# One mixer's query and key up-projections computed turned, on one Trainium2 core

## The chip, the cores and the metric

The kernel runs on one core of a Trainium2 chip. The metric is the device time of one execution in microseconds (us). TensorE (PE in the profile) multiplies, VectorE (DVE) and ScalarE (ACT) work elementwise, GpSimd (POOL) does small elementwise work and starts some DMAs, and SyncE (SP) starts the weight loads. Matmul results land in eight accumulator banks, from which VectorE and ScalarE take them out.

## The reference

Two layers of a hybrid encoder over 256 tokens of width 1024. Each layer has three token mixers A, B and C on one normalised input, cross-attention into 256 memory tokens, and a channel mixer (dense in layer 0, experts in layer 1). Everything is float32. The change is in mixer C, a latent attention with 8 heads:

```python
cq, ckv = rms_norm(cq, q_norm), rms_norm(ckv, kv_norm)        # (S, 384), (S, 256)
q = (cq @ w_uq).reshape(B, S, 8, 64 + 32)                     # plain part, rotary part
q_nope, q_rope = q[..., :64], apply_rope(q[..., 64:], cos, sin)
kv = (ckv @ w_ukv).reshape(B, S, 8, 64 + 64)
k_nope, vc = kv[..., :64], kv[..., 64:]
k_rope = apply_rope(kr, cos, sin)                             # one for all heads
s = (einsum(q_nope, k_nope) + einsum(q_rope, k_rope)) * 96 ** -0.5   # chunk mask, softmax, @ vc
```

## The kernel before

**Weights.** All weights stream through six raw slots, one load (a unit) each. A unit is cut into pieces of up to 1024 columns by row blocks (`plan`, `Columns`). Each piece is split in two: ScalarE copies the high part into `whi` (L560), VectorE subtracts it from the raw value into `wlo` (L563). There are four piece slots; a slot can be refilled once TensorE has counted the piece as used (`piece_used`). Each product is made three times: high x high, high x low, low x high. ScalarE and VectorE run their splits at places written out by hand among their other work: `sp_.upto(l, name, b, k)` splits every piece up to number k + 1 of that block. Nothing else orders the engines than these three hand-written sequences and the semaphores.

**Products.** `linear` (L2044, L2054, L2064) keeps 128 tokens stationary and streams up to 512 weight columns, so its result has tokens on the partitions. `linear_turned` (L2087), used in the cross-attention, keeps 128 weight columns stationary and streams 256 tokens, so its result comes out turned, features on the partitions. In mixer C the queries UQ (768 columns, in blocks of 512 and 256, 3 row blocks) and the keys and values UKV (1024 columns in two blocks, 2 row blocks) are made by `linear`, two token tiles each.

**Mixer C around the change.** The results are taken out into `qC`, `kC` (per token, 8 heads x 96) and `vC`, tile 0 by ScalarE (L1698), tile 1 by VectorE (L2534). GpSimd applies the rotary turn in place (L1503 to L1507) and copies the one rotary key to all heads (L1518). Attention needs features on the partitions: TensorE transposes 16 times for the keys (TK, one head and token tile each) and 16 times for the queries (TQ) (L2117), and ScalarE (L1728) and VectorE (L2632) take each four out into `kCT` and `qCT`, [96 rows, 8 heads, 256 tokens]. Then come the scores (L2139).

**Order on TensorE** in each layer: gate block GA; UQ; UKV; B's scores of tile 0; the first piece of YA; B's scores of tile 1; the rest of YA 0 and the first piece of YA 1; TK; the last piece of YA 1 and the first of GB 0; TQ; a piece of GB 0; C's scores of tile 0; a piece; C's scores of tile 1; a piece; B's first probabilities transposed; a piece of GB 1; B's weighing (L2178), which waits until both engines have taken the probabilities out into pTB; and so on.

**Order on VectorE** in the same stretch: splits of the first two UQ pieces; four rounds of top-k for B's selection (L2704, L2706); split of the third UQ piece; UQ and UKV taken out with splits and top-k rounds between; B's scores scaled (L2584); splits; the YA results merged (L2657); kCT; mask (L2624) and maximum (L2591) of B's tile 0; qCT; a split; mask; C's scores of tile 0 scaled (L2580); a split; maximum of B's tile 1. **On ScalarE**: gates; splits; tile 0 of UQ and UKV; kCT; B's exponentials (L1707), which wait for the maximum; qCT; two splits; normalising; exponentials of tile 1 with splits between; pTB (L1728).

## Time and profile before

| | |
|---|---|
| runs of the kernel, median of 3 | 1881.6 us (1881.29 to 1882.37) |
| the profiled execution | 1882.23 us, span 1880.9 us |
| mean granted TensorE clock | 0.998 |
| VectorE busy | 1507.9 us, 80% |
| ScalarE busy | 1275.0 us, 68% |
| GpSimd busy | 101.2 us, 5% |
| moved by DMA | 530.31 MB, mean 282 GB/s |

A span is the time from the first to the last instruction; the execution's own time is 1.3 us longer. Busy time counts an engine's instructions once where they overlap, and matmuls overlap: one starts before the one ahead of it has ended, so a group's duration divided by its count is not what one more costs, and the starts of neighbouring groups have to be compared. An idle time costs something only on the engine that sets the end.

### The profile page before, as it was taken

To read this page: it belongs to the slowest core of one execution; us is meant where nothing else is said; L and a number is where in the kernel's file an instruction comes from. 1 tells how busy PE (TensorE), PEld (TensorE's weight loads), DVE (VectorE), ACT (ScalarE), POOL (GpSimd) and SP (SyncE) were. 2 spreads that over 40 slices of the span, in tenths; PEclk is the share of its full clock that TensorE was granted. 3 is DMA by queue.
4 is the path that set the end of the run, shared out by engine and by line. 5 is a ranking of instruction groups with operands and counts; after the bars stand their busy time and mean duration, and the time that the engine had idled before them with its cause. 6 is when DMAs were issued, how large, how long until landed. Compare 5 with 4: busy or idle time off the path is not lost.

```text
span 1880.9 us, 27718 instructions
## 1 busy us (share of the span) xinstructions
PE 1866.2 (99%) x9512; PEld 1573.9 (84%) x9512; DVE 1507.9 (80%) x1683; ACT 1275.0 (68%) x1703; POOL 101.2 (5%) x130
## 2 busy tenths in 40 slices
PE   9999999999999999999999999999999999999997
PEld 8887898888888887898888888888888888888886
DVE  5897756555456898665899999999999999999898
ACT  5747544544445747554788888888888888888785
POOL 1020000000000010001430000000000000000000
PEclk9999999999999999999999999999999999999999
DMA  9555653855554454654599999999999999999995
GB/s 333 165 188 169 201 197 125 294 190 191 181 191 138 137 179 157 216 178 137 194 412 396 401 382 368 389 366 402 381 366 389 374 395 381 367 388 389 382 406 187
DMA packets 182990, 530.31 MB, mean 282 GB/s; under 512 B 9248, under 2 KB 18512, under 8 KB 182656
## 3 DMA queue, kind: packets, MB, share of 16 engines
q1 hardware_dynamic: 175568, 504.43, 73.4%
q0 software_dynamic: 4496, 16.82, 2.5%
q10 hardware_dynamic: 2848, 8.03, 1.1%
q8 instruction: 47, 0.77, 0.2%
q14 instruction: 31, 0.25, 0.0%
HBM read 517.56 MB, written 11.56 MB: 281 GB/s over the span
## 4 chain that ended last, share of the span: by engine, by line
PE 93%; DVE 2%; ACT 2%; DMA 1%; SPq 1%; issue 0%; POOL 0%; DVEq 0%; POOLq 0%
PE bank L982 16%; PE bank L969 16%; PE bank L970 16%; PE bank L2044 7%; PE bank L2054 7%; PE bank L2064 7%; PE bank L2087 5%; PE bank L744 4%; PE bank L757 4%; PE bank L753 4%; PE bank L2117 2%; PE bank L1020 1%; DMA raw<-in_w_in 1%; DVE wlo L563 1%; ACT smB L1707 1%; PE bank L2178 1%
## 5 line engine op out<-in xcount | busy, mean ns | idle before, releaser
L563 DVE TENSOR_TENSOR wlo<-raw,whi 128x1024 fp32r<-128x1024 f32 (+3 forms) x958 | 1134.4, 1217 | 197.7 <-ACT whi L560 163.4
L560 ACT ACTIVATE whi<-raw 128x1024 fp32r<-128x1024 f32 (+3 forms) x958 | 996.4, 1058 | 281.3 <-PE bank L982 151.1
L969 PE MATMUL bank<-whi,xg_hi 128*128 128x512 f32 x864 | 338.7, 392 | 0.0
L970 PE MATMUL bank<-whi,xg_lo 128*128 128x512 f32 x864 | 336.4, 389 | 0.0
L982 PE MATMUL bank<-wlo,xg_hi 128*128 128x512 f32 x896 | 276.2, 389 | 0.1
L982 PEld LDWEIGHTS bank<-wlo,xg_hi 128*128 128x128 f32 x896 | 168.1, 188 | 36.0 <-DVE wlo L563 0.8
L969 PEld LDWEIGHTS bank<-whi,xg_hi 128*128 128x128 f32 x864 | 162.3, 188 | 33.0 <-ACT whi L560 0.2
L970 PEld LDWEIGHTS bank<-whi,xg_lo 128*128 128x128 f32 x864 | 162.3, 188 | 32.9
L969 PE MATMUL bank<-whi,hidTw_hi 128*128 128x512 f32 x448 | 175.1, 391 | 0.0
L970 PE MATMUL bank<-whi,hidTw_lo 128*128 128x512 f32 x448 | 174.4, 389 | 0.0
L982 PE MATMUL bank<-wlo,hidTw_hi 128*128 128x512 f32 x448 | 138.0, 389 | 0.0
L2044 PE MATMUL bank<-whi,hT_hi 128*128 128x512 f32 (+3 forms) x512 | 131.9, 382 | 1.4 <-ACT whi L560 1.3
L2054 PE MATMUL bank<-whi,hT_lo 128*128 128x512 f32 (+3 forms) x512 | 126.9, 372 | 0.0
L2064 PE MATMUL bank<-wlo,hT_hi 128*128 128x512 f32 (+3 forms) x512 | 126.8, 372 | 0.0
L2044 PEld LDWEIGHTS bank<-whi,hT_hi 128*128 128x128 f32 x512 | 89.0, 188 | 21.4 <-issue 6.7
L2054 PEld LDWEIGHTS bank<-whi,hT_lo 128*128 128x128 f32 x512 | 92.4, 188 | 15.9
L2064 PEld LDWEIGHTS bank<-wlo,hT_hi 128*128 128x128 f32 x512 | 92.3, 188 | 15.4
L982 PEld LDWEIGHTS bank<-wlo,hidTw_hi 128*128 128x128 f32 x448 | 84.0, 188 | 17.7 <-DVE wlo L563 0.2
L970 PEld LDWEIGHTS bank<-whi,hidTw_lo 128*128 128x128 f32 x448 | 84.1, 188 | 17.2
L969 PEld LDWEIGHTS bank<-whi,hidTw_hi 128*128 128x128 f32 x448 | 84.1, 188 | 17.2
L744 PE MATMUL bank<-whi,hT_hi 128*128 128x512 f32 x224 | 60.6, 392 | 0.0
L757 PE MATMUL bank<-wlo,hT_hi 128*128 128x512 f32 x224 | 60.1, 390 | 0.0
(369 smaller groups left out, 2052.2 us busy)
## 6 DMA issues: line engine op xcount, KB each, us to landing
raw<-in_moe_w_gu SPq DMA_DIRECT2D x224, 1024.0 KB, 7.5
raw<-in_moe_w_down SPq DMA_DIRECT2D x112, 1024.0 KB, 7.3
raw<-in_w_in SPq DMA_DIRECT2D x33, 1024.0 KB, 5.1
raw<-in_ffn_w_gu SPq DMA_DIRECT2D x28, 1024.0 KB, 5.2
raw<-in_xa_wkv SPq DMA_DIRECT2D x16, 1024.0 KB, 5.0
raw<-in_ffn_w_down SPq DMA_DIRECT2D x14, 1024.0 KB, 4.9
raw<-in_w_branch SPq DMA_DIRECT2D x12, 1024.0 KB, 5.1
raw<-in_w_out SPq DMA_DIRECT2D x8, 1024.0 KB, 5.1
```

The lines of the kernel that those rows point to most:

```text
L560: self.eng.activation(whi[:, ps, 0:size], src, ACT.Copy).then_inc(high_ready, mark(high_ready, "high", p))
L563: self.eng.tensor_tensor(wlo[:, ps, 0:size], src, whi[:, ps, 0:size].bitcast(F32), ALU.subtract).then_inc(low_ready, mark(low_ready, "low" ...
L744: pe.matmul(bank[b][:, :], hi, wh, start=st, stop=False)
L753: pe.matmul(bank[b][:, :], lo, wh, start=False, stop=False)
L757: ins = pe.matmul(bank[b][:, :], hi, wl, start=False, stop=en)
L969: pe.matmul(bank[b][:, :], hi[:, k, 0:P], wh, start=first, stop=False)
L970: pe.matmul(bank[b][:, :], lo[:, k, 0:P], wh, start=False, stop=False)
L982: ins = pe.matmul(bank[b][:, :], hi[:, k, 0:P], wl, start=False, stop=last)
L2044: pe.matmul(outs[t], hi[:, k0 + kk, t * P:(t + 1) * P], whi[:, p % PIECE_SLOTS, kk * w_:(kk + 1) * w_], start=k0 + kk == 0, stop=False)
L2054: pe.matmul(outs[t], lo[:, k0 + kk, t * P:(t + 1) * P], whi[:, p % PIECE_SLOTS, kk * w_:(kk + 1) * w_], start=False, stop=False)
L2064: ins = pe.matmul(outs[t], hi[:, k, ts], wl, start=False, stop=k == blk.kt - 1)
L2087: ins = pe.matmul(bank[banks[u]][:, i * S:(i + 1) * S], side[:, p % PIECE_SLOTS, at_:at_ + P], x_of[:, k0 + kk, :], start=side is whi and ...
```

## The change

The weight columns are reordered on the host: for the queries, the 64 plain columns of all heads first (512), then the rotary columns of all heads (256) with the heads of each pair swapped; for the keys and values, all plain key columns first (512), then all values (512). Each of UQ and UKV becomes one block, cut into pieces by row block (3 of 768 columns, 2 of 1024).

- The plain parts are made turned: 128 weight columns (two heads) stationary, 256 tokens streamed. Their rows go straight into `qCT` and `kCT`, even heads to partitions 0 to 63, odd heads to 64 to 127, each by a copy on half the partitions. ScalarE takes out heads 0 to 3, VectorE 4 to 7.
- The rotary query columns and the values are made by token as before, in a second pass over the same pieces, which therefore stay in their slots until it has used them.
- The rotary parts lie in `qR` and `kR`, 32 columns and 32 zeros each, two heads side by side, and are transposed two heads at a time: 2 transposes for the keys, 8 for the queries. Odd heads hold rotary rows 0 to 31, zeros 32 to 63 and plain rows 64 to 127, so their scores run on 128 rows; even heads keep 96. One copy on each engine spreads the rotary key to four heads (1024 elements), and two on each take out the queries.
- GpSimd no longer copies the rotary key to eight heads but to two, ahead of the queries, and clears the zeros.
- VectorE's and ScalarE's sequences are rewritten around it.

```diff
--- before.py
+++ after.py
@@ -258,8 +258,10 @@
-        product(l, "UQ", w["mla_w_uq"][l], C_QL, 0, C_H * C_QK)
-        product(l, "UKV", w["mla_w_ukv"][l], C_KVL, 0, C_H * (C_NOPE + C_V))
+        product(l, "UQ", w["mla_w_uq"][l], C_QL, 0, C_H * C_QK, C_H * C_QK)
+        number += 1
+        product(l, "UKV", w["mla_w_ukv"][l], C_KVL, 0, C_H * (C_NOPE + C_V), C_H * (C_NOPE + C_V))
+        number += 1
...
@@ -659,13 +661,20 @@
...
+        def nope_jobs(b, u, tile):
+            v = heads(b[:, :], 2)
+            return [(tile[0:64, 4 * u:4 * u + 4:2, :], v[0:64]), (tile[64:P, 4 * u + 1:4 * u + 4:2, :], v[64:P])]
+
+        def rope_job(b, t):
+            return qR[:, t, :, 0:C_ROPE], heads(b[:, 0:256], C_H)
...
@@ -1511,19 +1514,21 @@
-                for t in range(NT):
-                    pool.wait_ge(freed[t][lin_bank(l, "UQ", 1, t)], at("evac", l, "UQ", 1, t))
-                    pool.wait_ge(freed[t][lin_bank(l, "UQ", 0, t)], at("evac", l, "UQ", 0, t))
-                for t in range(NT):
-                    pool.tensor_copy(kC[:, t, :, C_NOPE:C_QK],
-                                                tokC[:, t, 640:672].unsqueeze(1).to_broadcast([P, C_H, C_ROPE])).then_inc(
+                pool.memset(kR[:, :, :, C_ROPE:64], 0.0).then_inc(rope_step, mark(rope_step, l, "krope zero"))
+                for t in range(NT):
+                    pool.tensor_copy(kR[:, t, :, 0:C_ROPE],
+                                                tokC[:, t, 640:672].unsqueeze(1).to_broadcast([P, 2, C_ROPE])).then_inc(
                                                     k_rope_ready, mark(k_rope_ready, l, "krope", t))
                     pool.wait_ge(k_rope_ready, at(l, "krope", t))
+                pool.wait_ge(piece_used, at("lin", l, "UQ", "rope", 1))
+                pool.memset(qR[:, :, :, C_ROPE:64], 0.0).then_inc(rope_step, mark(rope_step, l, "qrope zero"))
+                for t in range(NT):
+                    pool.wait_ge(freed[t][rows_bank(l, "UQ", t)], at("evac", l, "UQ", "rope", t))
                 for t in range(NT):
                     tmp = [rope_tmp[:, i, :].rearrange("p (h r) -> p h r", h=C_H) for i in range(4)]
...
@@ -1868,18 +1901,19 @@
                 sp_.upto(l, "UQ", 0, 0)
                 gates(l, "GA", 1)
+                sp_.upto(l, "UKV", 0, -1)
+                nope_out(l, "UQ", qCT)
                 sp_.upto(l, "UKV", 0, 0)
-                for b in range(2):
-                    evac(l, "UQ", b, 0, lambda bb: [(uq_dst(0, b), bb[:, 0:512 - 256 * b], 1.0)])
+                rope_out(l)
                 sp_.upto(l, "YA", 0, 0)
-                for b in range(2):
-                    evac(l, "UKV", b, 0, lambda bb: ukv(bb, 0, b))
+                nope_out(l, "UKV", kCT)
+                values_out(l)
 
                 sp_.upto(l, "YA", 1, 0)
                 sp_.upto(l, "GB", 0, 0)
-                take_out(l, "TK", TK(l))
+                key_ropes_out(l)
                 softmax(l, "B", 0, 8, P, smB[0])
-                take_out(l, "TQ", TQ(l))
+                query_ropes_out(l)
                 sp_.upto(l, "GB", 0, 1)
                 sp_.upto(l, "GB", 0, 2)
                 normalise(l, "B", 0, smB[0])
@@ -2110,6 +2144,63 @@
+            def nope_products(l, name, first_kt, n_):
+                blk = blocks[(l, name, 0)]
+                u_, off, k0, kp = blk.pieces[n_]
+                p = blk.piece0 + n_
+                for n, (side, x_, ready, key) in enumerate(((whi, cT_hi, high_ready, "high"), (whi, cT_lo, None, None), (wlo, cT_hi, low_ready, "low"))):
+                    if ready is not None:
+                        pe.wait_ge(ready, at(key, p))
+                    for u in range(2):
+                        for i in range(2):
+                            c = 256 * u + 128 * i
+                            ins = pe.matmul(bank[nope_bank(l, name, u)][:, i * S:(i + 1) * S], side[:, p % PIECE_SLOTS, c:c + P], x_[:, first_kt + k0, :],
+                                            start=n == 0 and k0 == 0 and i == 0, stop=n == 2 and k0 == blk.kt - 1 and i == 1)
+                        if n == 2 and k0 == blk.kt - 1:
+                            b = nope_bank(l, name, u)
+                            ins.then_inc(bank_full[b], mark(bank_full[b], "lin", l, name, "nope", u))
+
+            def queries_c(l):
+                blk = blocks[(l, "UQ", 0)]
+                for u in range(2):
+                    fill(pe, nope_bank(l, "UQ", u), ("act", "dve")[u])
+                for n_ in range(3):
+                    nope_products(l, "UQ", 0, n_)
+                for t in range(NT):
+                    fill(pe, rows_bank(l, "UQ", t), ("act", "dve")[t])
+                for k in range(3):
+                    p = blk.piece0 + k
+                    for n, (side, x_) in enumerate(((whi, cT_hi), (whi, cT_lo), (wlo, cT_hi))):
+                        ropes = side[:, p % PIECE_SLOTS, C_H * C_NOPE:blk.width]
+                        for t in range(NT):
+                            b = rows_bank(l, "UQ", t)
+                            ins = pe.matmul(bank[b][:, 0:256], x_[:, k, t * P:(t + 1) * P], ropes, start=n == 0 and k == 0, stop=n == 2 and k == 2)
+                            if n == 2 and k == 2 and t == 0:
+                                ins.then_inc(bank_full[b], mark(bank_full[b], "lin", l, "UQ", "rope", 0))
+                    ins.then_inc(piece_used, mark(piece_used, "used", p))
+                same("lin", l, "UQ", "rope", 1)
...
@@ -2276,10 +2367,8 @@
-                linear(l, "UQ", 0, cT_hi, cT_lo)
-                linear(l, "UQ", 1, cT_hi, cT_lo)
-                linear(l, "UKV", 0, cT_hi[:, 3:5], cT_lo[:, 3:5])
-                linear(l, "UKV", 1, cT_hi[:, 3:5], cT_lo[:, 3:5])
@@ -2290,23 +2379,33 @@
+                pe.wait_ge(rope_step, at(l, "krope zero"))
                 for t in range(NT):
                     pe.wait_ge(k_rope_ready, at(l, "krope", t))
-                    for b in range(2):
-                        pe.wait_ge(freed[t][lin_bank(l, "UKV", b, t)], at("evac", l, "UKV", b, t))
-                for i, (b, _, _) in enumerate(TK(l)):
-                    turn([(kC[:, i // 2, 4 * (i % 2) + j, :], C_QK, j * P) for j in range(4)], b, ("act", "dve")[i % 2], l, "TK", i)
+                fill(pe, KR_BANK, "act", "dve")
+                for t in range(NT):
+                    ins = pe.transpose(bank[KR_BANK][:, t * P:(t + 1) * P], kR[:, t].rearrange("p n r -> p (n r)"), ident)
+                ins.then_inc(bank_full[KR_BANK], mark(bank_full[KR_BANK], l, "TKR"))
                 linear(l, "YA", 1, oT_hi, oT_lo, first=1)
                 linear(l, "GB", 0, hT_hi, hT_lo, last=1)
                 pe.wait_ge(rope_step, at(l, "qrope1", "done"))
-                for i, (b, _, _) in enumerate(TQ(l)):
-                    turn([(qC[:, i // 2, 4 * (i % 2) + j, :], C_QK, j * P) for j in range(4)], b, ("act", "dve")[i % 2], l, "TQ", i)
+                for t, b in enumerate(QR_BANK):
+                    fill(pe, b, "act", "dve")
+                    pairs = qR[:, t].rearrange("p (i n) r -> p i (n r)", n=2)
+                    for i in range(4):
+                        ins = pe.transpose(bank[b][:, i * P:(i + 1) * P], pairs[:, i], ident)
+                    ins.then_inc(bank_full[b], mark(bank_full[b], l, "TQR", t))
                 linear(l, "GB", 0, hT_hi, hT_lo, first=1, last=2)
-                q_of = lambda hh: qCT[0:C_QK, hh]
-                k_of = lambda hh: kCT[0:C_QK, hh]
-                for i in range(4):
-                    pe.wait_ge(freed[i % 2][4 + i], at(l, "TK", i, "out"))
-                    pe.wait_ge(freed[i % 2][4 + i], at(l, "TQ", i, "out"))
+                rows_of = lambda hh: slice(0, P if hh % 2 else C_QK)
+                q_of = lambda hh: qCT[rows_of(hh), hh]
+                k_of = lambda hh: kCT[rows_of(hh), hh]
...
@@ -2624,6 +2723,34 @@
+
+            def nope_out(l, name, tile):
+                b = nope_bank(l, name, 1)
+                dve.wait_ge(bank_full[b], at("lin", l, name, "nope", 1))
+                jobs = nope_jobs(bank[b], 1, tile)
+                dve.tensor_copy(*jobs[0])
...
+            def key_ropes_out(l):
+                dve.wait_ge(bank_full[KR_BANK], at(l, "TKR"))
+                dve.tensor_copy(kCT[64:C_QK, 0::2, :], bank[KR_BANK][64:C_QK, 0:S].unsqueeze(1).to_broadcast([C_ROPE, 4, S])).then_inc(
+                    dve_freed[KR_BANK], mark(dve_freed[KR_BANK], l, "TKR", "out", 1))
+
+            def query_ropes_out(l):
+                for t, b in enumerate(QR_BANK):
+                    dve.wait_ge(bank_full[b], at(l, "TQR", t))
+                    dve.tensor_copy(qCT[64:C_QK, 0::2, t * P:(t + 1) * P], heads(bank[b][64:C_QK, :], 4)).then_inc(
+                        dve_freed[b], mark(dve_freed[b], l, "TQR", t, "out", 1))
 
@@ -2796,32 +2923,32 @@
                 topk(l, 1, 0, 4)
                 sp_.upto(l, "UQ", 0, 1)
-                for b in range(2):
-                    evac(l, "UQ", b, 1, lambda bb: [(uq_dst(1, b), bb[:, 0:512 - 256 * b], 1.0)])
-                    sp_.upto(l, "UKV", 0, b - 1)
+                nope_out(l, "UQ", qCT)
+                sp_.upto(l, "UKV", 0, -1)
+                rope_out(l)
+                sp_.upto(l, "UKV", 0, 0)
+                topk(l, 1, 4, 6)
+                nope_out(l, "UKV", kCT)
                 sp_.upto(l, "YA", 0, 0)
-                topk(l, 1, 4, 6)
-                for b in range(2):
-                    evac(l, "UKV", b, 1, lambda bb: ukv(bb, 1, b))
-                    if b == 0:
-                        for t in range(NT):
-                            dve.wait_ge(k_rope_ready, at(l, "krope", t))
-                        dve.wait_ge(bias_loaded[1], at("bias", 1))
-                        scaled_scores(l, "B", 0, pair_banks(0), smB[0], biasB, HD ** -0.5)
-                        topk(l, 1, 6, 8)
+                values_out(l)
+                for t in range(NT):
+                    dve.wait_ge(k_rope_ready, at(l, "krope", t))
+                dve.wait_ge(bias_loaded[1], at("bias", 1))
+                scaled_scores(l, "B", 0, pair_banks(0), smB[0], biasB, HD ** -0.5)
+                topk(l, 1, 6, 8)
 
                 sp_.upto(l, "YA", 1, 0)
                 scaled_scores(l, "B", 1, pair_banks(1), smB[1], biasB, HD ** -0.5)
                 for t in range(NT):
                     merge(l, "YA", 0, t, True)
                 sp_.upto(l, "GB", 0, -1)
-                take_out(l, "TK", TK(l))
+                key_ropes_out(l)
                 sp_.upto(l, "GB", 0, 0)
                 add_mask(l, 0)
                 masked_max(l, "B", 0, 8, P, smB[0])
                 for t in range(NT):
                     merge(l, "YA", 1, t, True)
-                take_out(l, "TQ", TQ(l))
+                query_ropes_out(l)
                 sp_.upto(l, "GB", 0, 1)
...
```

## Rows read from the trace of the kernel before

**Rows 1.** The page's part 1: busy time, share and instructions of each engine.
```profile
PE 1866.2 (99%) x9512; PEld 1573.9 (84%) x9512; DVE 1507.9 (80%) x1683; ACT 1275.0 (68%) x1703; POOL 101.2 (5%) x130
```
**Rows 2.** Waits of PE, whole span: line <- releaser: us in total, times, longest.
```profile
PE bank L2044 <- ACT whi L560: 1.3, 2, 0.8
...
PE bank L2178 <- ACT pTB L1728: 0.6, 2, 0.3
```
**Rows 3.** The chain that ended last, 95 to 150 us: start, us, what.
```profile
122.71 0.69 DVE kCT L2632
...
126.96 2.57 ACT smB L1707 x13
...
130.15 0.96 ACT qCT L1728 x2
...
136.16 0.69 DVE smC L2580
...
143.25 0.95 ACT whi L560
...
147.12 0.48 ACT pTB L1728
...
147.65 1.08 PE bank L2178 x4
```
**Rows 4.** Timeline of PE, layer 1: start, us, what, idle before <- releaser.
```profile
716.45 1.08 PE L2178 MATMUL bank<-pTB,vB 128*64 128x512 f32 x4 [0.34 <-ACT pTB L1728]
```
**Rows 5.** Timeline of PE, 96 to 103 us, the queries.
```profile
96.65 1.07 PE L2044 MATMUL bank<-whi,cT_hi 128*128 128x512 f32 x4
97.56 1.07 PE L2054 MATMUL bank<-whi,cT_lo 128*128 128x512 f32 x4
...
100.73 0.88 PE L2044 MATMUL bank<-whi,cT_hi 128*128 128x256 f32 x6
...
102.16 0.88 PE L2064 MATMUL bank<-wlo,cT_hi 128*128 128x256 f32 x6
```
**Rows 6.** Timeline of PE, 275 us, turned products of the cross-attention.
```profile
275.15 1.12 PE L2087 MATMUL bank<-hT_hi,wlo 128*128 128x256 f32 x8
```
**Rows 7.** Timeline of PE, transposes of kC and the group after.
```profile
120.76 1.91 PE L2117 MATMUL bank<-cst,kC 128*96 128x128 f32 x16
122.43 1.17 PE L2044 MATMUL bank<-whi,oT_hi 128*128 128x512 f32 x4
```
**Rows 8.** Timeline of PE, scores of B (64 rows) and of C (96 rows).
```profile
108.44 1.71 PE L2139 MATMUL bank<-kiT,qBT 64*128 64x128 f32 x16
...
132.51 1.95 PE L2139 MATMUL bank<-kCT,qCT 96*128 96x128 f32 x16
```
**Rows 9.** Groups by line of PE: count | busy us, mean ns | idle before.
```profile
L2117 PE MATMUL bank<-cst,kC 128*96 128x128 f32 x32 | 3.8, 272 | 0.0
```
**Rows 10.** Timeline of VectorE, 100 to 127 us.
```profile
100.03 0.96 DVE L563 TENSOR_TENSOR wlo<-raw,whi 128x768 fp32r<-128x768 f32 x1
100.93 0.69 DVE L2534 COPY qC<-bank 128x512 f32<-128x512 f32 x1
101.54 1.22 DVE L563 TENSOR_TENSOR wlo<-raw,whi 128x1024 fp32r<-128x1024 f32 x1
103.08 0.42 DVE L2534 COPY qC<-bank 128x256 f32<-128x256 f32 x1 [0.33 <-PE bank L2064]
103.42 3.89 DVE L563 TENSOR_TENSOR wlo<-raw,whi 128x1024 fp32r<-128x1024 f32 x3
...
114.31 2.34 DVE L563 TENSOR_TENSOR wlo<-raw,whi 128x1024 fp32r<-128x1024 f32 x2
...
125.70 1.22 DVE L2591 TENSOR_REDUCE sstats<-smB 128x8 f32<-128x1024 f32 x1
```
**Rows 11.** Timeline of PE, first piece of the gate block GB 1.
```profile
144.34 1.17 PE L2044 MATMUL bank<-whi,hT_hi 128*128 128x512 f32 x4
```
**Rows 12.** Timeline of VectorE, a fill on 64 partitions.
```profile
141.18 0.48 DVE L2640 MEMSET smC<- 64x512 f32 x1
```

More of the change, by code:

```diff
@@ L660, in TB, with nope_bank, rows_bank @@
             return [(4 + i, (qBT, kiT)[i % 2][:, :, i // 2 * P:(i // 2 + 1) * P], heads(bank[4 + i][:, :], 4)) for i in range(4)]
-        def TK(l):
-            return [(4 + i, kCT[0:C_QK, 4 * (i % 2):4 * (i % 2) + 4, i // 2 * P:(i // 2 + 1) * P], heads(bank[4 + i][0:C_QK, :], 4))
-                    for i in range(4)]
-        def TQ(l):
-            return [(4 + i, qCT[0:C_QK, 4 * (i % 2):4 * (i % 2) + 4, i // 2 * P:(i // 2 + 1) * P], heads(bank[4 + i][0:C_QK, :], 4))
-                    for i in range(4)]
+        KR_BANK, QR_BANK = 4, (5, 6)
+        def nope_bank(l, name, u):
+            return lin_bank(l, name, 0, u)
+        def rows_bank(l, name, t):
+            return 2 * ((blocks[(l, name, 0)].number + 1) % 2) + t
+        def nope_jobs(b, u, tile):
[3 more added lines that the diff above has]
+            return qR[:, t, :, 0:C_ROPE], heads(b[:, 0:256], C_H)
         def twice(ap, n):
@@ L1721, in normalise, with rope_out, values_out @@
                         probs_by_act, mark(probs_by_act, l, m, "P by act", t))
+            def nope_out(l, name, tile):
+                b = nope_bank(l, name, 0)
+                act.wait_ge(bank_full[b], at("lin", l, name, "nope", 0))
+                jobs = nope_jobs(bank[b], 0, tile)
+                act.activation(jobs[0][0], jobs[0][1], ACT.Copy)
+                act.activation(jobs[1][0], jobs[1][1], ACT.Copy).then_inc(act_freed[b], mark(act_freed[b], "evac", l, name, "nope", 0))
+            def rope_out(l):
+                b = rows_bank(l, "UQ", 0)
+                act.wait_ge(bank_full[b], at("lin", l, "UQ", "rope", 0))
+                act.activation(*rope_job(bank[b], 0), ACT.Copy).then_inc(act_freed[b], mark(act_freed[b], "evac", l, "UQ", "rope", 0))
+            def values_out(l):
+                b = rows_bank(l, "UKV", 0)
+                act.wait_ge(bank_full[b], at("lin", l, "UKV", "v", 0))
+                act.activation(vC[:, 0], heads(bank[b][:, :], C_H), ACT.Copy).then_inc(act_freed[b], mark(act_freed[b], "evac", l, "UKV", "v", 0))
+            def key_ropes_out(l):
+                act.wait_ge(bank_full[KR_BANK], at(l, "TKR"))
+                act.activation(kCT[0:64, 1::2, :], bank[KR_BANK][0:64, 0:S].unsqueeze(1).to_broadcast([64, 4, S]), ACT.Copy).then_inc(
+                    act_freed[KR_BANK], mark(act_freed[KR_BANK], l, "TKR", "out", 0))
+            def query_ropes_out(l):
+                for t, b in enumerate(QR_BANK):
+                    act.wait_ge(bank_full[b], at(l, "TQR", t))
+                    act.activation(qCT[0:64, 1::2, t * P:(t + 1) * P], heads(bank[b][0:64, :], 4), ACT.Copy).then_inc(
+                        act_freed[b], mark(act_freed[b], l, "TQR", t, "out", 0))
             def take_out(l, key, jobs):
@@ new lines, in keys_values_c @@
+            def keys_values_c(l):
+                blk = blocks[(l, "UKV", 0)]
+                for u in range(2):
+                    fill(pe, nope_bank(l, "UKV", u), ("act", "dve")[u])
+                for n_ in range(2):
+                    nope_products(l, "UKV", 3, n_)
+                for t in range(NT):
+                    fill(pe, rows_bank(l, "UKV", t), ("act", "dve")[t])
+                for k in range(2):
+                    p = blk.piece0 + k
+                    for n, (side, x_) in enumerate(((whi, cT_hi), (whi, cT_lo), (wlo, cT_hi))):
+                        values = side[:, p % PIECE_SLOTS, C_H * C_NOPE:blk.width]
+                        for t in range(NT):
+                            b = rows_bank(l, "UKV", t)
+                            ins = pe.matmul(bank[b][:, 0:512], x_[:, 3 + k, t * P:(t + 1) * P], values,
+                                            start=n == 0 and k == 0, stop=n == 2 and k == 1)
+                            if n == 2 and k == 1 and t == 0:
+                                ins.then_inc(bank_full[b], mark(bank_full[b], "lin", l, "UKV", "v", 0))
+                    ins.then_inc(piece_used, mark(piece_used, "used", p))
+                same("lin", l, "UKV", "v", 1)
```

49 lines of the change are left out of this document (38 added, 11 removed).

## The prediction

> **What bounds the kernel now.** I read the page's busy shares first [rows 1]: TensorE is busy for 1866.2 of 1880.9 us. Its list of waits over the whole span [rows 2] holds almost nothing: 1.3 us for weight splits early on and 0.6 us, twice 0.3, for one eviction of probabilities, pTB, once in each layer. Read alone, that says that every TensorE instruction taken away comes off the time. The chain that ended last, asked for the stretch of this change, says otherwise [rows 3]: up to the transposes of kC it runs on TensorE, steps at 122.71 us to VectorE (kCT), and then goes through VectorE and ScalarE (mask, maximum, exponentials, qCT, splits, the larger score tile) without touching TensorE until the pTB eviction ends and TensorE starts weighing at 147.65. So from 122.7 to 147.6 us TensorE is full, but nothing that it does is late: it can gain there only if the VectorE/ScalarE chain comes forward too. Layer 1 repeats this 568.8 us later, with the same wait [rows 4].
>
> **TensorE's account, per layer.** 512-column matmuls follow one another every 0.227 us (four in 0.91), 256-column ones every 0.12 (twelve in 1.43) [rows 5]; products of exactly the new form, weights stationary, in the cross-attention, fit the same spacing: eight last 1.12 us where six of these last 0.88, so 0.12 for each one more [rows 5, 6]. Thirty 512-column products (18 of the queries, 12 of the keys) become sixty of 256: 60 x 0.12 - 30 x 0.227 = +0.4. The rotary columns (18 of 256) and the values (12 of 512) stay. Transposes: 32 become 2 + 8. Sixteen take 1.67 us from their start to the next group's, 0.104 each [rows 7]; 22 fewer save 2.3. The scores of mixer C keep their columns; 128 rows in place of 96 for odd heads are priced at nothing: a group of 16 on 64 rows lasts 1.71 us, on 96 rows 1.95, and by that pair 32 more rows on half the heads would be at most 0.12 us a group [rows 8]. Balance: -1.9 us per layer, -3.8 for two.
>
> At the transposes a duration can mislead. The rows give each one 0.27 us [rows 9], but they overlap and follow at 0.104. The Trainium skill ("TensorE: Matmul & The Clock Gate", Part 4) gives about 275 ns for a 128x128 transpose in a kernel's context; as a price it would make the 44 removed transposes worth 12.1 us instead of 4.6. The trace agrees with it as a duration and not as a cost.
>
> **A new wait in the queries.** The third query piece is needed earlier. Before, TensorE got to it at 100.73 and to its low half at 102.16 [rows 5]. Now the plain products of the first two pieces take 24 x 0.12 = 2.9 us from 96.65, the third starts at 99.53 and wants its low half at 100.49. VectorE still runs four rounds of top-k before that split and ends it at 100.03 + 0.96 = 100.99 [rows 10]. So the plain products end near 101.5 instead of 101.0: a stall of 0.5 us. TensorE's balance is then -1.4 per layer.
>
> **VectorE's chain, per layer.** Spacings, from start to start in [rows 10]: a 512-element copy out of the accumulators 0.61, a 256-element one 0.34, a 1024-column low split 1.14 (two last 2.34, the last one 1.2). Between 100.03 and the end of the maximum, on which the exponentials start at 126.96 [rows 3], it makes eight evictions before the change: qC 0.61 + 0.34, kC and vC 4 x 0.335, kCT 2 x 0.61, together 3.5 us. After, seven, with more elements each, because the plain parts leave on 64 partitions at a time: plain queries 2 x 0.61, rotary 0.34, plain keys 2 x 0.61, values 0.61, one key rotary copy of 1024 elements 1.14, together 4.5. That is +1.0. Against it VectorE loses idle time. The spacings of its whole list before add to 25.45 of 26.9 us, so it idles 1.45: 0.33 stand at the copy at 103.08, 0.4 inside the three splits from 103.42 (3.89 where 3.5 would do), the rest before its two kCT copies, which wait for the transposes [rows 10]. After, I find one idle stretch, 0.8, from 100.93 to 101.7, when the plain queries are finished. Step by step: plain queries to 102.9; split of key piece 0 to 104.1 (TensorE wants it at 104.65); rotary 104.4; key piece 1 105.6 (wanted 106.1); two rounds of top-k 107.5; plain keys 108.7; two splits 111.0; values 111.6; scores B 112.9; top-k 115.4; two splits 117.7; scores B 120.2; merge 121.4; split 122.5; key rotary, whose two transposes are ready since 122.1, 123.7; split 124.8; mask 126.05; maximum 127.3. Before it ended at 126.93. **The chain is 0.37 us late, and nothing of TensorE's saving is in it.**
>
> From there the order is unchanged: ScalarE's exponentials, two qCT copies of 512 elements (they end at 131.11 in the chain), a high split, VectorE's low split, mask, the scaling of C's first scores, the second maximum, exponentials, pTB [rows 3]. All of it moves by 0.37. What TensorE saves turns into waits: it gets to C's first scores at 131.15 and finds ScalarE's copy done at 131.5 (0.35 of waiting); it gets to the larger scores at 136.1 and its first bank is free at 136.6, since VectorE's second scaling ended at 136.85, the first 0.6 earlier, and both move (0.5); the first piece of the second gate block waits for its high half, which ended at 144.20 and now ends at 144.6, where TensorE started it at 144.34 [rows 3, 11]; and the pTB eviction, 147.60 before, ends at 147.97. TensorE weighs at 148.0 instead of 147.65. After that point it is the bound again, and nothing gives the shift back.
>
> **What costs nothing.** GpSimd: the turn of the queries is the same operations behind the rotary eviction and is needed only at 127.5, some 23 us after it; if that cover went, the query transposes would wait for it directly. ScalarE: one more half-partition copy for each plain part, in a stretch in which it is mostly idle; of its splits only the high half of key piece 1 is near, done 1.4 us ahead. SP queue: one weight load less per layer, with the same bytes in all; TensorE waits for no load [rows 2].
>
> **Sum.** 2 x 0.37 = +0.75. The profiled execution took 1882.23 us around its span of 1880.9; the median of the three runs is 1881.6. So 1883.0 beside the profiled one, 1882.35 beside the median; I give 1882.4.
>
> **Bounds.** The 64-partition copy has no row. Above: full-partition copies, 0.61, taken, since the copy on 96 partitions lasts the same 0.69 as the one on 128 [rows 3, 10]. Below: a 64-partition fill of 512 elements lasts 0.48 [rows 12], 0.2 less than a copy; four in the chain would give 0.8 back. The 1024-element copy: above, the 1.22 of the maximum, which reads 1024 elements [rows 10]; below 1.14 less the 0.07 that one start costs. Together -0.5 to +0.45 per layer, 1880.6 to 1882.5; with the scatter of the three runs 1880.2 to 1883.4.
>
> **Rivals.** (A) TensorE's count decides: the chain is shorter than I make it, and the saved instructions come off. For it: 99% busy and waits of 0.3 us. Against it: the chain of rows 3 and a list of VectorE steps without gaps. It gives 1881.6 - 2 x 1.4 - up to 2 x 0.37 for the wait removed, 1878.1 to 1878.8; without my stall 1877.8. 0.14. (B) Slower: the weight slots. All three query pieces are held until the rotary pass, so key piece 1 can be split only once that pass has used the first, and its low half stands behind two evictions on VectorE. I make it ready 0.45 us before TensorE wants it. From that point on TensorE waits for it, up to a whole high and low split (1.0 + 1.2) [rows 3, 10], and VectorE's chain behind it moves by the same: 2 x (2.2 + 0.37) = +5.1, 1886.7. Against it: every step ahead of it has a row. 0.05. (C) In between, a chain up to 1 us early per layer: 1879.6 to 1880.6. 0.11. The forecast itself: 0.70.
>
> **How the numbers follow.** The range takes in the forecast with its bounds, most of (C), and some unlisted delay above: 1879.6 to 1884.0. 0.2% is 3.8 us, about what a measurement of this kernel can tell from no change: (A) stands at that line, so faster gets 0.06, slower 0.05, same 0.89.
>
> **What would show it.** Right: transposes of 2 and 8 in each layer; a TensorE wait of 0.5 us for wlo in the queries; VectorE without a wait between 102 and 122 us; TensorE waits before both score groups of C; the first pTB weighing near 148.0, the second layer's near 716.45 + 0.75 = 717.2. Wrong: if the weighing starts at 146.5 or before, the chain was shorter and (A) holds; if TensorE waits for wlo in the keys, (B).

## Result and profile after

The changed kernel takes 1884.95 us, the median of 20 runs (1884.17 to 1886.75), against 1881.91 us for 20 runs of the kernel before on the same chip (1881.2 to 1882.65). The ratio is 1.0016, with a 95% interval of 1.001 to 1.0022: slower by 3.04 us. By the medians that is 0.16%, within the 0.2% of the class with the chance of 0.89, but 2.55 us above the predicted 1882.4 and 0.95 us above the top of the range. The profiled execution took 1884.39 us around a span of 1882.6 us.

The page's part 1 after the change, beside [rows 1]:

```profile
PE 1862.8 (99%) x9528; PEld 1571.7 (83%) x9528; DVE 1510.4 (80%) x1681; ACT 1276.9 (68%) x1701; POOL 101.8 (5%) x134
```

TensorE is busy for 3.4 us less, and the kernel ends later. The waits of TensorE over the whole span, beside [rows 2] (line <- releaser: us in total, times, longest), say where that went:

```profile
PE bank L2230 <- ACT qCT L1753: 4.1, 2, 2.1
...
PE bank L2157 <- DVE wlo L565: 0.7, 2, 0.4
PE bank L2269 <- ACT pTB L1761: 0.7, 2, 0.3
```

The first row is new and large: in each layer TensorE stands 2.1 us ahead of C's first scores, until ScalarE has taken out the queries. I measure from here on a **stretch**: from TensorE's first query product to its first weighing of B's probabilities. Before, it lasts 51.00 us in layer 0 (96.65 to 147.65, [rows 3, 5]) and 50.99 in layer 1. After, the timeline of TensorE (start, us, what, idle before <- releaser) gives:

```profile
96.26 0.64 PE L2157 MATMUL bank<-cT_hi,whi 128*128 128x256 f32 x4
...
100.65 0.74 PE L2157 MATMUL bank<-cT_hi,wlo 128*128 128x256 f32 x4 [0.40 <-DVE wlo L565]
...
121.34 0.38 PE L2387 MATMUL bank<-cst,kR 128*128 128x128 f32 x2
...
127.03 1.03 PE L2396 MATMUL bank<-cst,qR 128*128 128x128 f32 x8
...
132.93 2.02 PE L2230 MATMUL bank<-kCT,qCT 96*128 96x128 f32 x16 [2.13 <-ACT qCT L1753]
...
145.45 1.16 PE L2078 MATMUL bank<-whi,hT_hi 128*128 128x512 f32 x4 [0.58 <-ACT whi L562]
...
148.76 1.08 PE L2269 MATMUL bank<-pTB,vB 128*64 128x512 f32 x4 [0.34 <-ACT pTB L1761]
...
718.90 1.08 PE L2269 MATMUL bank<-pTB,vB 128*64 128x512 f32 x4 [0.33 <-ACT pTB L1761]
```

The stretch is 52.50 us (96.26 to 148.76), +1.50, and in layer 1 52.33 (666.57 to 718.90), +1.34. Together +2.84, beside 3.04 between the medians. Between the two stretches nothing moves (517.81 us from the weighing to the next first query product, in both kernels). The two profiled executions themselves differ by less, 1.7 us in span: the changed kernel's was 0.39 ahead before the first stretch and 0.75 faster behind the second, and what makes these two is open. The waits that the profile records in the first stretch are 0.40 + 2.13 + 0.58 + 0.34 = 3.45 us. Without them it is 49.05, and before it is 51.00 - 0.34 = 50.66: TensorE's own work did get shorter, by at least 1.6 us per layer (the last pair of experiments gives 1.9, because a wait costs more than its recorded idle time), and its waits took the rest and more back.

The chain that ended last, 95 to 150 us, beside [rows 3] (start, us, what):

```profile
100.65 0.74 PE bank L2157 x4
...
117.15 1.14 DVE wlo L565
...
123.17 1.22 DVE kCT L2746
...
128.07 1.32 ACT smB L1712 x7
...
131.27 0.96 ACT qCT L1753 x2
...
148.23 0.49 ACT pTB L1761
...
148.76 1.08 PE bank L2269 x4
```

It now steps to VectorE at 117.15, where before it did so at 122.71, and never comes back to TensorE ahead of the weighing. At 117.15 VectorE does not wait: its timeline has no idle time from 101.43 to the end of the maximum. That timeline, 99 to 127 us, is what the miss is read from:

```profile
99.64 0.96 DVE L565 TENSOR_TENSOR wlo<-raw,whi 128x768 fp32r<-128x768 f32 x1
101.43 0.68 DVE L2731 COPY qCT<-bank 64x512 f32<-64x512 f32 x1 [0.83 <-PE bank L2157]
102.12 0.69 DVE L2732 COPY qCT<-bank 64x512 f32<-64x512 f32 x1
102.85 1.23 DVE L565 TENSOR_TENSOR wlo<-raw,whi 128x1024 fp32r<-128x1024 f32 x1
104.11 0.42 DVE L2737 COPY qR<-bank 128x256 f32<-128x256 f32 x1
...
107.55 0.68 DVE L2731 COPY kCT<-bank 64x512 f32<-64x512 f32 x1
108.24 0.69 DVE L2732 COPY kCT<-bank 64x512 f32<-64x512 f32 x1
108.97 2.75 DVE L565 TENSOR_TENSOR wlo<-raw,whi 128x1024 fp32r<-128x1024 f32 x2
111.75 0.69 DVE L2742 COPY vC<-bank 128x512 f32<-128x512 f32 x1
...
121.92 1.22 DVE L565 TENSOR_TENSOR wlo<-raw,whi 128x1024 fp32r<-128x1024 f32 x1
123.17 1.22 DVE L2746 COPY kCT<-bank 32x1024 f32<-32x1024 f32 x1
124.42 1.23 DVE L565 TENSOR_TENSOR wlo<-raw,whi 128x1024 fp32r<-128x1024 f32 x1
...
126.82 1.22 DVE L2690 TENSOR_REDUCE sstats<-smB 128x8 f32<-128x1024 f32 x1
```

The split that starts it stands 3.38 us behind the first query product in both kernels (99.64 - 96.26; 100.03 - 96.65). The maximum that releases the exponentials ends, on the chain, at 128.05; before, at 126.93. From one to the other it is 28.41 us against 26.90: +1.51, all of the stretch's growth. The forecast had +0.37 for it. The experiments are about the 1.14 in between.

Two things stand out. A copy on half the partitions lasts as long as a full one, but the next instruction starts **after its end**: 0.69 and 0.73 from start to start (101.43, 102.12, 102.85), where full-partition copies follow at 0.61; and around the key rotary copy the starts are 1.25 apart (121.92, 123.17, 124.42), where splits follow at 1.14. And the two splits at 108.97 take 2.75 us, where two take 2.34 at 114.31 in the kernel before [rows 10]. At 108.77 GpSimd has begun to turn the second half of the queries (timeline of GpSimd, after):

```profile
104.68 2.93 POOL L1506 TENSOR_TENSOR rope_tmp<-qR,cst 128x128 f32<-128x128 f32 x4 [0.48 <-DVE qR L2737]
...
108.77 3.79 POOL L1506 TENSOR_TENSOR rope_tmp<-qR,cst 128x128 f32<-128x128 f32 x4
```

The kernel before has the same thing where I had read it otherwise: its three splits of 3.89 us [rows 10] stand beside this in its timeline of GpSimd:

```profile
103.77 2.47 POOL L1518 COPY kC<-tokC 128x256 f32<-128x256 f32 x2 [16.94 <-DVE qC L2534]
106.32 2.93 POOL L1503 TENSOR_TENSOR rope_tmp<-qC,cst 128x128 f32<-128x128 f32 x4
...
110.41 2.09 POOL L1503 TENSOR_TENSOR rope_tmp<-qC,cst 128x128 f32<-128x128 f32 x4
```

The last line shows what four such products take with no split beside them: 2.09 us.

### The profile page after: what moved, and what is told of

It reads as the page before. It is cut to its first block, busy times and chain, and to the rows that moved or that the text cites. A ratio compares the mean times of both kernels' runs of the same rounds, so it can differ in the third digit from the quotient of the medians.

```text
span 1882.6 us, 27751 instructions
## 1 busy us (share of the span) xinstructions
PE 1862.8 (99%) x9528; PEld 1571.7 (83%) x9528; DVE 1510.4 (80%) x1681; ACT 1276.9 (68%) x1701; POOL 101.8 (5%) x134
## 4 chain that ended last, share of the span: by engine, by line
PE 92%; DVE 5%; ACT 1%; DMA 1%; issue 1%; SPq 0%; POOL 0%; DVEq 0%; POOLq 0%
PE bank L985 16%; PE bank L972 16%; PE bank L973 16%; PE bank L2078 6%; PE bank L2088 6%; PE bank L2098 6%; PE bank L2121 5%; PE bank L747 4%; PE bank L760 4%; PE bank L756 4%; PE bank L2208 2%; DVE wlo L565 2%; PE bank L1023 1%; DMA raw<-in_w_in 1%; ACT smB L1712 1%; PE bank L2269 1%
```

## Experiments

All kernels but the last are the changed kernel with an edit. The first query product starts at 96.1 to 97.4 us in them, before anything that they change, so a single run's whole time can be off by about a microsecond; the stretch is what I compare, layer 0 / layer 1.

### VectorE's halves all start at partition 0

```diff
-            return [(tile[0:64, 4 * u:4 * u + 4:2, :], v[0:64]), (tile[64:P, 4 * u + 1:4 * u + 4:2, :], v[64:P])]
+            return [(tile[64:P, 4 * u + 1:4 * u + 4:2, :], v[64:P]), (tile[0:64, 4 * u:4 * u + 4:2, :], v[0:64])]
...
-                dve.tensor_copy(*jobs[0])
-                dve.tensor_copy(*jobs[1]).then_inc(dve_freed[b], mark(dve_freed[b], "evac", l, name, "nope", 1))
+                for u in range(2):
+                    b = nope_bank(l, name, u)
+                    dve.wait_ge(bank_full[b], at("lin", l, name, "nope", u))
+                    dve.tensor_copy(*nope_jobs(bank[b], u, tile)[1]).then_inc(dve_freed[b], mark(dve_freed[b], "evac", l, name, "nope", u, 1))
```

The other way round for ScalarE, which takes both upper halves.

> Only who takes which half: VectorE takes partitions 0 to 63 of both plain banks, ScalarE 64 to 127 of both; in the changed kernel each took both halves of one bank. Same copies, same elements. The stretch below is the time from TensorE's first query product to its first weighing of B's probabilities in layer 0: 51.00 us before (96.65 to 147.65), 52.50 after (96.26 to 148.76). Theory H (a VectorE instruction that begins on other partitions than the one before waits until that one has ended; 0.08 to 0.12 us each time): VectorE's plain copies follow one another at 0.61 instead of 0.69 to 0.73 and the splits behind them at 1.14; the stretch falls by about 0.4, to 52.1, 0.8 us for the run. Rival P (a copy on half the partitions is simply slower): spacings stay at 0.69 or more, stretch 52.5, no change. ScalarE's plain copies stay at 0.61 or rise.

1883.38 us (10 runs) against 1881.95 for the kernel before (13), ratio 1.0007 [0.9998, 1.0017]. Stretch 51.64 (97.07 to 148.71) / 51.55: -0.86 / -0.78 against the changed kernel. VectorE's timeline:

```profile
102.01 1.28 DVE L2732 COPY qCT<-bank 64x512 f32<-64x512 f32 x2 [0.60 <-PE bank L2157]
103.21 1.21 DVE L565 TENSOR_TENSOR wlo<-raw,whi 128x1024 fp32r<-128x1024 f32 x1
...
107.83 1.28 DVE L2732 COPY kCT<-bank 64x512 f32<-64x512 f32 x2
109.04 2.83 DVE L565 TENSOR_TENSOR wlo<-raw,whi 128x1024 fp32r<-128x1024 f32 x2
```

Two copies and the step to the split take 1.20 and 1.21 us (102.01 to 103.21, 107.83 to 109.04), where they took 1.42 both times. The instructions, their sizes and durations are the same; the partition on which each one starts no longer changes. So it is not the half that costs but the **change of the starting partition**: 0.22 and 0.21 for the two plain parts. The two copies now also read two banks instead of one, but that cannot explain the step to the split, which reads no bank and started 0.73 behind the copy, nor the key rotary copy between two splits.

The cost reaches past the next instruction. In the changed kernel the rotary copy at 104.11 starts behind the end of the split ahead of it (102.85 + 1.23 = 104.08), and the value copy at 111.75 behind that of its two splits (111.72); both read a bank from partition 0, and the last copy out of a bank had started at 64. In this kernel both start before the end: 104.40 with a split that ends at 104.42, 111.80 with splits that end at 111.87.

The gain was twice what I expected: the first copy now waits only for the first bank (0.60 idle instead of 0.83), the first split and the rotary copy are 0.07 closer, and behind top-k one instruction lasts 0.29 instead of 0.39, for which I have no cause.

The Trainium skill ("VectorE: DVE Perf Modes", Two Vector instructions with no wait between them) says that an instruction is held until every earlier one has finished if its input or output starts in another group of 32 partitions than the last one in the same memory, the accumulators or the other one. The trace agrees, the two later copies included; the price is here 0.07 to 0.12 us a time.

### The third split ahead of the fourth top-k round

```diff
-                topk(l, 1, 0, 4)
+                topk(l, 1, 0, 3)
                 sp_.upto(l, "UQ", 0, 1)
+                topk(l, 1, 3, 4)
```

> Only VectorE's order: the low split of the third query piece ahead of the fourth top-k round instead of behind it. If the idle 0.8 us on VectorE ahead of the plain query copies and TensorE's 0.4 us wait for wlo belong to one cause, the late split, both go: VectorE idles some 0.2 us, the stretch falls by 0.55 to 0.65, to about 51.9. Rival: TensorE's saving there is swallowed at the next wait and VectorE's chain is set by ScalarE instead; the stretch stays at 52.5.

1883.59 us, a single run. Stretch 52.22 (96.09 to 148.31) / 52.10: -0.28 / -0.23, half of what was expected. The wait for wlo was gone, but this time TensorE slowed down behind its wait. Timeline of TensorE, and the windows of 4 us (busy us of PE, PEld, DVE, ACT, POOL; granted clock; DMA share, GB/s):

```profile
132.14 2.33 PE L2230 MATMUL bank<-kCT,qCT 96*128 96x128 f32 x16 [2.11 <-ACT qCT L1753]
134.12 2.05 PE L2078 MATMUL bank<-whi,hT_hi 128*128 128x512 f32 x4
135.97 1.63 PE L2088 MATMUL bank<-whi,hT_lo 128*128 128x512 f32 x4
```
```profile
134.00:138.00 4.00, 4.00 (x14) 3.24 (x13) 3.93 (x4) 0.00 (x0) 0.00 (x0) 0.61 0.00 0
```

The granted clock was 0.61 there in this execution, a mean between the two levels of 1.2 and 2.4 GHz; the changed kernel, with a wait of 2.13 us at the same place, shows 1.00 in the same window. Was it the edit or chance? I ran the same kernel again.

> The kernel of the third split moved ahead of the fourth top-k round, run again and timed, to tell what took its gain. Theory (the clock): TensorE stands 2.1 us ahead of C's first scores, and where its clock falls to 0.6 behind that, about 0.3 us per layer is lost; the fall comes back in both layers, the stretch is again 52.2 and 52.1, and the time is 1883.6 to 1884.4. Rival (chance): the clock stays at 1.00 as in the changed kernel, the stretch is 51.85 in both layers, 0.6 shorter than the changed kernel's, and the time is near 1883.5 to 1883.8 by the median of the rounds, 1884.95 - 2 x 0.6.

1884.36 us (1883.25 to 1884.67, 10 runs), ratio 1.0012 [1.0003, 1.0022]. The same window, and the first weighing:

```profile
134.00:138.00 4.00, 4.00 (x25) 3.37 (x25) 3.96 (x4) 0.64 (x1) 0.00 (x0) 1.00 0.00 0
```
```profile
149.29 1.08 PE L2269 MATMUL bank<-pTB,vB 128*64 128x512 f32 x4 [0.30 <-ACT pTB L1761]
```

So the edit does not decide it: the same kernel with the same wait shows 0.61 once and 1.00 once. Here the clock stays at 1.00, the stretch is 51.91 (97.38 to 149.29) / 51.81, -0.59 / -0.52, as first expected: the stall in the queries is on the chain. It cost more than its 0.40 of recorded idle time: the plain query products take 4.31 us here (97.38 to 101.69) and 4.97 in the changed kernel (96.26 to 101.23), 0.66 more. My number for the whole time was too low, though (1883.5 to 1883.8); of the 1.1 us that the two stretches give, the medians show 0.6, less than their scatter lets one settle.

### Without the turn of the queries on GpSimd

```diff
-                    turn(qR[:, t, :, 0:16], qR[:, t, :, 16:32], c, s_, tmp, f"qrope{t}")
+                    pool.memset(rope_tmp[:, 0, 0:1], 0.0).then_inc(rope_step, mark(rope_step, l, f"qrope{t}", "done"))
+                    pool.wait_ge(rope_step, at(l, f"qrope{t}", "done"))
```

It leaves out the rotary turn of the queries.

> The rotary turn of the queries on GpSimd is left out (12 operations per layer; two one-element fills in their place). Theory G (VectorE's splits and GpSimd's operations stand in one another's way): the two splits at 108.97, which last 2.75 us together, last 2.35, and the stretch falls by 0.4 to 0.5, to about 52.05. Rival: they waited for ScalarE's high halves or for nothing that has to do with GpSimd; 2.75 and 52.5 stay.

1883.78 us, a single run. Stretch 52.01 (96.41 to 148.42) / 51.95: -0.49 / -0.38. The two splits:

```profile
109.11 2.36 DVE L565 TENSOR_TENSOR wlo<-raw,whi 128x1024 fp32r<-128x1024 f32 x2
```

2.36 us, not 2.75. Up to them VectorE's list stands where it did (12.70 us behind the first query product, 12.71 in the changed kernel); behind them it is 0.40 ahead (values at 111.50 - 96.41, against 111.75 - 96.26). GpSimd's turn costs VectorE 0.4 us a layer where the two meet. It depends on which was there first: the first turn, at 104.68, begins beside a split that is already running (104.45). That split lasts its usual 1.22 us, and it is GpSimd that pays, with 2.93 us for its four products instead of 2.09. The Trainium skill ("SBUF — State Buffer", Who interferes with whom) lets VectorE, with two inputs in that memory, and a GpSimd instruction reading it lock each other out of a shared pair of ports, whoever comes first keeping it for the whole instruction. The trace agrees: beside the two splits both grow, GpSimd's four products to 3.79 us.

### All key rotary copies on ScalarE

```diff
                 act.wait_ge(bank_full[KR_BANK], at(l, "TKR"))
+                act.activation(kCT[64:C_QK, 0::2, :], bank[KR_BANK][64:C_QK, 0:S].unsqueeze(1).to_broadcast([C_ROPE, 4, S]), ACT.Copy)
                 act.activation(kCT[0:64, 1::2, :], bank[KR_BANK][0:64, 0:S].unsqueeze(1).to_broadcast([64, 4, S]), ACT.Copy).then_inc(
...
-                key_ropes_out(l)
```

> The 32-partition, 1024-element key rotary copy goes from VectorE to ScalarE, behind the one that it makes there while it idles 5.3 us. If VectorE's chain sets the weighing: the stretch falls by that copy and its two held starts, 1.25 + 0.1, to 51.1 or 51.2. Rival (TensorE's own work or ScalarE's sets it): it falls by less than 0.3. With plain copies only and no held starts: by 1.14.

1881.74 us, a single run. Stretch 51.13 (96.48 to 147.61) / 50.97: -1.37 / -1.36. ScalarE's timeline, then TensorE's:

```profile
122.00 1.02 ACT L1747 ACTIVATE kCT<-bank 32x1024 f32<-32x1024 f32 x1 [1.88 <-PE bank L2388]
```
```profile
131.65 2.02 PE L2231 MATMUL bank<-kCT,qCT 96*128 96x128 f32 x16 [0.60 <-ACT qCT L1754]
```

One instruction of 1.22 us taken from VectorE brings the weighing 1.37 us forward: the copy and its two held starts (2 x 1.25 - 1.14 = 1.36), where a copy without held starts would give 1.14. VectorE is the bound of this stretch one for one, and ScalarE, idle for 1.88 us ahead of this copy, makes it for nothing. The wait ahead of C's first scores is 0.60 instead of 2.13.

### Each query transpose made three times

```diff
-                    for i in range(4):
+                    for i in (0, 1, 2, 3) * 3:
                         ins = pe.transpose(bank[b][:, i * P:(i + 1) * P], pairs[:, i], ident)
```

> The changed kernel with each of its 8 query transposes made three times: 16 more per layer, 1.67 us of TensorE, 3.3 us for the run. If the VectorE/ScalarE chain sets the end of the stretch, they cost nothing: stretch 52.5, TensorE's wait before C's first scores falls from 2.1 to 0.5, the run stays within 0.4 of 1884.9. If TensorE's count matters: stretch 54.2, run 1888.2.

1884.13 us, a single run, 0.8 below the changed kernel's median where I had allowed 0.4. Stretch 52.51 (96.08 to 148.59) / 52.31, against 52.50 / 52.33: nothing. TensorE's waits over the whole span have one row in place of the 4.1 us:

```profile
PE bank L2230 <- issue: 0.8, 2, 0.4
```

Sixteen transposes more per layer, 1.7 us of TensorE, vanish in the wait. The transposes that the change removed were worth nothing as long as this wait stood. (The run says nothing of TensorE's products ahead of VectorE's first copy: those it does wait for, 0.83 us.)

### All moves together, and the kernel before with those that it has

The first joins the halves, the third split, the key rotary copies and two further moves: ScalarE takes out both value tiles, and VectorE takes all query rotary copies, so that ScalarE can go straight on.

```diff
+                    act.activation(vC[:, t], heads(bank[b][:, :], C_H), ACT.Copy).then_inc(act_freed[b], mark(act_freed[b], "evac", l, "UKV", "v", t))
...
                     dve.wait_ge(bank_full[b], at(l, "TQR", t))
+                    dve.tensor_copy(qCT[0:64, 1::2, t * P:(t + 1) * P], heads(bank[b][0:64, :], 4))
...
-                values_out(l)
...
-                query_ropes_out(l)
```

> The changed kernel with its evictions placed by what the runs so far showed: VectorE takes partitions 0 to 63 of the plain banks and ScalarE 64 to 127; the third query piece's low split ahead of the last top-k round; ScalarE takes out all values and all key rotary copies, in its idle time; VectorE takes out all query rotary parts, in its own, so that ScalarE's next high split follows the exponentials at once. If the chain of VectorE and ScalarE is what cost the change its gain, it is now 1.7 us shorter than in the kernel before, the stretch is 49.3 (51.00 before, 52.50 after) and the run 1878.5, 0.18% below before. Rival (TensorE has no net saving in the turned form, or new waits eat it): stretch 50.5 to 51.0, run 1881 to 1882.

1878.05 us (1877.88 to 1878.56, 11 runs) against 1881.89 for the kernel before (21), ratio 0.9979 [0.997, 0.9988]: 3.84 us faster than the kernel before and 6.9 faster than the changed one. Stretch 49.11 (96.76 to 145.87) / 49.12. Its chain that ended last, 95 to 150 us:

```profile
127.01 0.45 PE bank L2391 x4
127.48 0.68 DVE qCT L2736
...
145.34 0.49 ACT pTB L1757
...
145.87 1.08 PE bank L2264 x4
```

Up to the query transposes it is all TensorE again. TensorE's timeline at the first piece of the second gate block:

```profile
142.57 1.16 PE L2073 MATMUL bank<-whi,hT_hi 128*128 128x512 f32 x4
```

The second asks what the moves alone are worth. It is the kernel before with the third split earlier, all kCT evictions on ScalarE and all qCT evictions on VectorE (its values stay where they were, and half-partition copies it has none):

```diff
-                topk(l, 1, 0, 4)
+                topk(l, 1, 0, 3)
                 sp_.upto(l, "UQ", 0, 1)
+                topk(l, 1, 3, 4)
...
-                take_out(l, "TK", TK(l))
+                for i, (bk, dst, src_) in enumerate(TK(l)):
+                    act.wait_ge(bank_full[bk], at(l, "TK", i))
+                    act.activation(dst, src_, ACT.Copy).then_inc(act_freed[bk], mark(act_freed[bk], l, "TK", i, "out"))
```

> The kernel before with the same moves as far as it has them: the split ahead of the last top-k round, all key transposes taken out by ScalarE, all query transposes by VectorE. If TensorE's own work sets it once the chain is relieved, only the present waits go, 0.3 to 0.4 us per layer: stretch 50.6, run 1881.2. Rival (the gain of the last kernel comes from the moves and not from the turned form): it gains as much as that one, stretch below 50, run below 1879.5.

1880.88 us (1880.03 to 1881.81, 11 runs) against the same 1881.89, ratio 0.9994 [0.9985, 1.0003]: 1.0 us faster by the medians, which the interval does not separate from nothing. Stretch 50.28 (96.42 to 146.70) / 50.26, without a TensorE wait in it. In the chain that ended last, 95 to 150 us, the weighing follows on TensorE's own work:

```profile
146.77 1.01 PE bank L2179 x4
```

The same piece in TensorE's timeline here:

```profile
143.78 1.17 PE L2045 MATMUL bank<-whi,hT_hi 128*128 128x512 f32 x4
```

TensorE is the bound throughout, so that no further move of evictions could shorten this stretch. The pair isolates TensorE's side of the change, if what waits still cost the first of the two is taken off. The profile records 0.33 us of idle time there, but from start to start the weighing follows 1.40 us behind the group ahead of it instead of 1.00, and the first piece of the second gate block follows the transposes ahead of it by 1.10 (141.47 to 142.57) instead of 0.79 (142.99 to 143.78), with no idle time recorded. So TensorE's own time is 49.11 - 0.40 - 0.31 = 48.40 against 50.28, 1.9 us per layer less. Of this, 1.17 reach the weighing. The medians of the two kernels are 2.83 us apart: that is what the turned form is worth, and only with VectorE out of the way.

## Why the prediction was wrong

**Right: what bounds.** The forecast was that VectorE's and ScalarE's chain sets the weighing, that TensorE's saving turns into waits, and that the kernel does not get faster. The chain, the 4.1 us of waits, and the tripled transposes, which cost nothing, show it. Rival (A) falls by the same run, and by the stretch, which grew. Rival (B) falls too: TensorE shows no wait for a low half in the keys; the only one, 0.40, is in the queries, where I had 0.5. Transposes of 2 and 8 are there, and VectorE has no wait between 102 and 122 us.

**Right: TensorE's account.** Forecast -1.9 per layer without stalls; measured -1.9 between the last two experiments. There the products up to B's first scores take 12.19 us (96.76 to 108.95) instead of 11.79, +0.40 as forecast, and the transposes 0.92 instead of 3.33, -2.41 where 2.3 were forecast. The stall in the queries cost 0.66, not 0.5.

**Wrong: the term "+0.37 per layer".** It was made of spacings of 0.61 for the half-partition copies and 1.14 for the key rotary copy, and of 0.4 us inside three splits booked as idle time that the change would take up. VectorE's chain grew by 1.51, and the weighing of layer 1 started at 718.90, not 717.2. Set against my list, shifted to the changed kernel's start, the 1.14 more are:

| step of the working | forecast | measured | from |
|---|---|---|---|
| plain queries, two copies | 1.20 | 1.42 | 101.43 to 102.85 |
| plain keys, two copies | 1.20 | 1.42 | 107.55 to 108.97 |
| split, rotary eviction and split behind it | 2.7 | 2.73 | 102.85 to 105.58 |
| two splits beside GpSimd | 2.3 | 2.78 | 108.97 to 111.75 |
| split and key rotary copy behind it | 2.3 | 2.50 | 121.92 to 124.42 |
| start of the plain query copies | 101.31 | 101.43 | |

That is 0.22 + 0.22 + 0.03 + 0.48 + 0.20 + 0.12 = 1.27; the other steps together came out 0.13 shorter. The last row is the stall that cost 0.66 and not 0.5. In causes, two were missed:

- **Held starts, 0.22 + 0.22 + 0.20 + 0.03 = 0.67.** I bounded the half-partition copy by its duration, 0.61 at most, and asked only whether a smaller copy is shorter. It isn't. What it lacks is the overlap with its neighbours. My upper bound, "full-partition copies, 0.61, taken", was no upper bound, since the row that it rests on shows a copy between instructions that start on the same partition. The first experiment gave 0.43 of this back at the two pairs of copies; the key rotary run, which takes the copy away altogether, gained the 1.37 that its held starts call for, and not 1.14.
- **GpSimd's contention, 0.40 to 0.48.** I booked "0.4 inside the three splits" as idle time that VectorE would lose. It was no waiting: the third of them alone lasts 1.42 us, as VectorE's timeline of the kernel before shows,

```profile
105.90 1.42 DVE L563 TENSOR_TENSOR wlo<-raw,whi 128x1024 fp32r<-128x1024 f32 x1
```

with GpSimd's copies and products beside it. So I read it as no slack to take up; that is read from the timeline, since no run takes GpSimd's work out of the kernel before. In the changed kernel the same cost stands at the splits at 108.97, where the turn now meets them, and the run without the turn took it away there.

Behind the exponentials the forecast held in its mechanism and not in its sizes: the wait ahead of C's first scores is 2.13 instead of 0.35: ScalarE's last copy ends 1.11 later than forecast (131.5, shifted by 0.39 to this kernel's start), at 132.22 (131.17 + 1.05), and TensorE starts only 0.71 behind that end. The 2.13 take up the 0.5 that I had ahead of the larger ones; those now follow without a wait.

**What stays open.** Why the clock fell in one execution behind a 2.11 us wait and not in others behind the same wait. What the 0.71 us between ScalarE's copy and C's first scores are. The 0.13 us by which the other steps were shorter. And the few tenths by which the gain of the earlier split is smaller in the median than in the stretches.

## What to carry to other kernels

Where an edit takes work from a busy engine and gives a little to another, find out first which of them is late at the next meeting point; lengthening the one in doubt, as with the tripled transposes, tests it in one run. A wait can cost more than the idle time recorded for it; compare the starts around it with those of a kernel that does not wait. Price an eviction by the distance between starts in the order in which it will stand, and keep consecutive VectorE instructions on one starting partition: one half for each engine, not two halves for each. A group that is slower than its count times the usual spacing is slack only once its releaser is found; look first at what GpSimd does beside it.

## What the runs showed of the hardware

- VectorE: an instruction that starts on another partition than the one before it did not overlap with it. It cost 0.08 us between two 512-element copies, 0.12 ahead of the split behind them and 0.11 ahead of the key rotary copy and of the split behind it. The same held for a copy out of a bank where the last copy out of a bank, with a split in between, had started on another partition. Instructions of the same start overlapped.
- VectorE and GpSimd, both reading the common memory: two 1024-column splits took 2.75 us instead of 2.36, and GpSimd's four products 3.79 instead of the 2.09 without a split beside them. A split that was already running kept its 1.22 us, and the four products took 2.93.
- A TensorE wait of 2.1 us was followed once, in both layers of one execution, by a granted clock of 0.61 over 4 us, at a price of 0.3 us a layer; in the changed kernel and in the repeated run the clock stayed at 1.00 behind the same wait.
